# Second attention: three-pass query and value units, GpSimd pair sums of the query squares, and inverse query norms applied per logit row

## The diff under test

The nine query units and the two value units are split into high and low parts, as are the four latent tiles, and TensorE makes three passes for each product. ScalarE makes the high parts and VectorE the low parts, between the steps that they had before; four of VectorE's lie between the rounds of its selection. GpSimd adds the two squares of each head, and TensorE sums one tile for each head. The key latents are multiplied by the query gain once (`key_g`) in place of the queries, which stay unnormalised; the root of the norms is transposed so that the inverse norm of a query is one number for each row of the logits, and the softmax start multiplies by it and adds the bias in one operation, then takes the maximum in another. The value units are placed around the transposes and the first two heads' logits, and their six results lie in four PSUM banks in a new order. Two semaphores of other phases are replaced by others, with the same waits.

```diff
-IN_PARTS = {_name: {"mix_out": 0, "b_in": 5}.get(_name, _units) for _name, _units, *_ in PHASES}
+IN_PARTS = {_name: {"mix_out": 0}.get(_name, _units) for _name, _units, *_ in PHASES}
...
         relu = m3(2, TILE_W)
+        key_g = relu
...
             def up_q(j):
 
                 u = UNIT0["b_in"] + 5 + j
-                pe.wait_ge(slot_loaded[u % RING], (u // RING + 1) * 16)
+                pe.wait_ge(split_done, SPLIT0["b_in"] + 5 + j + 1)
                 for b in range(4):
                     if j == 0:
                         pe.wait_ge(acc_free, OUT0["b_in"] + 3 + b)
                     else:
                         pe.wait_ge(q_copied, 4 * j + b - 3)
                     for k in range(2):
-                        c0 = (2 * b + k) * P
-                        last = nc.tensor.matmul(ps[:, (b + 2) % 4, 0:SEQ], ring[:, u % RING, c0:c0 + P], lat[:, k, META:T],
-                                                start=k == 0, stop=k == 1)
+                        w, dst = slice((2 * b + k) * P, (2 * b + k + 1) * P), ps[:, (b + 2) % 4, 0:SEQ]
+                        nc.tensor.matmul(dst, w_hi[:, u % RING, w], o_hi[:, k, META:T], start=k == 0, stop=False)
+                        nc.tensor.matmul(dst, w_hi[:, u % RING, w], o_lo[:, k, META:T], start=False, stop=False)
+                        last = nc.tensor.matmul(dst, ring_lo[:, u % RING, w], o_hi[:, k, META:T], start=False, stop=k == 1)
                     if b < 3:
                         last.then_inc(part_mm, 1)
                 last.then_inc(unit_done, 1)
 
-            pe.wait_ge(lat_done, 2)
+            pe.wait_ge(lat_split, 2)
             up_q(0)
...
             def q_square_sum(hd):
 
-                for k in range(2):
-                    i = 2 * hd + k
-                    pe.wait_ge(qa_sq, i + 1)
-                    if i == 0:
-                        pe.wait_ge(lat_std, 3)
-                    nc.tensor.matmul(ps[0:HEADS, 4, 0:SEQ], q_mean[:, HEADS - 1 - hd:2 * HEADS - 1 - hd], sq[:, i % 8, 0:SEQ],
-                                     start=i == 0, stop=i == 2 * HEADS - 1).then_inc(qa_stat, 1)
+                pe.wait_ge(qa_pair, hd + 1)
+                if hd == 0:
+                    pe.wait_ge(lat_std, 3)
+                nc.tensor.matmul(ps[0:HEADS, 4, 0:SEQ], q_mean[:, HEADS - 1 - hd:2 * HEADS - 1 - hd], sq[:, 2 * hd % 8, 0:SEQ],
+                                 start=hd == 0, stop=hd == HEADS - 1).then_inc(qa_stat, 1)
...
+            def turn_roots():
+
+                pe.wait_ge(head_root, 3)
+                for t in range(2):
+                    last = nc.tensor.transpose(ps[:, 5, TILE_W + t * HEADS:TILE_W + (t + 1) * HEADS],
+                                               q_inv[0:HEADS, 0, t * P:(t + 1) * P], ident[0:HEADS, 0:HEADS])
+                last.then_inc(head_spread, 1)
+
+            def b_logit(hd):
+
+                if hd < 2:
+                    pe.wait_ge(qa_ready, 2)
+                    pe.wait_ge(q_copied, 35 + hd)
+                else:
+                    pe.wait_ge(b_soft_in, hd - 1)
+                for t, (c0, n) in enumerate(((0, TILE_1), (TILE_1, T))):
+                    for k in range(2):
+                        last = nc.tensor.matmul(ps[:, hd % 2, c0:c0 + n], q_abs[:, 2 * hd + k, t * P:(t + 1) * P], key_g[:, k, 0:n],
+                                                start=k == 0, stop=k == 1)
+                last.then_inc(b_logits, 1)
+
             u = UNIT0["b_in"] + 14
-            for k in range(2):
-                pe.wait_ge(slot_loaded[(u + k) % RING], ((u + k) // RING + 1) * 16)
+            pe.wait_ge(split_done, SPLIT0["b_in"] + 16)
+            pe.wait_ge(lat_split, 4)
             for c, (t0, n) in enumerate(CHUNKS):
                 for half in range(2):
                     i = 2 * c + half
+                    if i == 2:
+                        pe.wait_ge(relu_done, 8)
                     pe.wait_ge(q_copied, 36 + i - 3)
                     for k in range(2):
-                        last = nc.tensor.matmul(ps[0:n, (2 + i) % 4, :], lat[:, 2 + k, t0:t0 + n],
-                                                ring[:, (u + k) % RING, half * 512:(half + 1) * 512], start=k == 0, stop=k == 1)
+                        dst, w = ps[0:n, (2, 3, 6, 7, 2, 3)[i], :], slice(half * 512, (half + 1) * 512)
+                        x_hi, x_lo = o_hi[:, 2 + k, t0:t0 + n], o_lo[:, 2 + k, t0:t0 + n]
+                        nc.tensor.matmul(dst, x_hi, w_hi[:, (u + k) % RING, w], start=k == 0, stop=False)
+                        nc.tensor.matmul(dst, x_lo, w_hi[:, (u + k) % RING, w], start=False, stop=False)
+                        last = nc.tensor.matmul(dst, x_hi, ring_lo[:, (u + k) % RING, w], start=False, stop=k == 1)
                     if (c, half) == (2, 1):
                         last.then_inc(unit_done, 2)
                     else:
                         last.then_inc(part_mm, 1)
-
-            def spread_q(hd):
-
-                if hd == 0:
-                    pe.wait_ge(head_inverse, 3)
-                    pe.wait_ge(q_copied, 42)
-                if hd >= 2:
-                    pe.wait_ge(qa_ready, 2 * hd - 2)
-                nc.tensor.matmul(ps[:, 2 + hd % 2, 0:SEQ], ident[0:HEADS, hd:hd + 1].broadcast_to([HEADS, P]), q_inv[0:HEADS, 0, :],
-                                 start=True, stop=True).then_inc(head_spread, 1)
-
-            def b_logit(hd):
-
-                pe.wait_ge(qa_ready, 2 * hd + 2)
-                if hd >= 2:
-                    pe.wait_ge(b_soft_in, hd - 1)
-                for t, (c0, n) in enumerate(((0, TILE_1), (TILE_1, T))):
-                    for k in range(2):
-                        last = nc.tensor.matmul(ps[:, hd % 2, c0:c0 + n], q_abs[:, 2 * hd + k, t * P:(t + 1) * P], lat[:, 2 + k, 0:n],
-                                                start=k == 0, stop=k == 1)
-                last.then_inc(b_logits, 1)
+                    if i == 1:
+                        turn_roots()
+                    elif i in (2, 3):
+                        b_logit(i - 2)
 
             def b_value(hd):
                 pe.wait_ge(b_p_ready, hd + 1)
...
                 nc.tensor.transpose(ps[:, 5, 0:P], w[:, META:TILE_1], ident)
                 nc.tensor.transpose(ps[:, 5, P:2 * P], w[:, TILE_1 + META:TILE_1 + META + P], ident)
                 nc.tensor.transpose(ps[:, 5, 2 * P:3 * P], w[:, TILE_1 + META + P:TILE_W], ident).then_inc(b_turned, 1)
-                if hd + 4 < HEADS:
-                    spread_q(hd + 4)
                 if hd + 2 < HEADS:
                     b_logit(hd + 2)
                 pe.wait_ge(b_copied, 2 * hd + 2)
+                if hd == 0:
+                    pe.wait_ge(q_copied, 42)
                 pair = hd // 2
                 if hd % 2 == 0 and pair >= 2:
                     pe.wait_ge(o_ready, KD + pair - 1)
...
                 nc.tensor.matmul(o[:, 0:SEQ], v_b[:, 1, e], pb_1[:, hd % 2, 0:SEQ], start=False, stop=False)
                 nc.tensor.matmul(o[:, P:SEQ], v_b[:, 2, e], pb_1[:, hd % 2, SEQ:SEQ + P], start=False, stop=True).then_inc(b_o_mm, 1)
 
-            spread_q(0)
-            spread_q(1)
-            for hd in range(2):
-                b_logit(hd)
-                spread_q(hd + 2)
             for hd in range(HEADS):
...
+            def lat_low(k):
+
+                dve.wait_ge(hw_high, 2 * KD + k + 1)
+                c0 = META if k < 2 else 0
+                V_.tensor_tensor(o_lo[:, k, c0:T], lat[:, k, c0:T], o_hi[:, k, c0:T].bitcast(F32), ALU.subtract).then_inc(lat_split, 1)
+
             scale_lat(0)
             scale_lat(1)
             low("b_in", 3)
             scale_lat(2)
             low("b_in", 4)
+            low("b_in", 5)
...
             norm_lat(0)
             V_.tensor_tensor(k_idx[:, 0, :], result("b_in", 4, T), rstd[:, :], ALU.mult).then_inc(acc_free, 1)
+            lat_low(0)
+            lat_low(1)
+            low("b_in", 6)
...
+            low("b_in", 7)
+            low("b_in", 8)
...
                     link(V_.match_replace(sel[:, 0, a0:a1], top8[:, 0, 8 * t:8 * t + 8], sel[:, 0, a0:a1], TAKEN))
+                if r % 2:
+                    low("b_in", 9 + r // 2)
             V_.tensor_scalar(sel[:, 0, :], sel[:, 0, :], TAKEN / 2, NEG, ALU.is_gt, ALU.mult).then_inc(sel_ready, 1)
-
-            dve.wait_ge(head_root, 3)
-            V_.reciprocal(q_inv[0:HEADS, 0, :], q_inv[0:HEADS, 0, :]).then_inc(head_inverse, 1)
+            lat_low(2)
+            lat_low(3)
+            for c in range(13, 16):
+                low("b_in", c)
+
+            for k in range(2):
+                V_.tensor_scalar(key_g[:, k, 0:T], lat[:, 2 + k, :], g_b[:, 0, k:k + 1], None, ALU.mult).then_inc(qa_ready, 1)
 
             sb_ = small_b[:, 0, :]
-
-            def norm_q(hd):
-
-                dve.wait_ge(head_spread, HEADS + KD + hd + 1)
-                for k in range(2):
-                    x = q_abs[:, 2 * hd + k, :]
```

(108 more changed lines are left out.)

## The computation

```python
SEQ, N_META, D_MODEL = 256, 16, 1024
B_HEADS, B_Q_RANK, B_KV_RANK, B_VD = 16, 256, 256, 64
IDX_HEADS, IDX_DIM = 8, 64

def _dsa_attention(h, pos, cid, w_in, latent_norm, w_uq, q_norm, w_uv, rel_bias, k_sel):
    c_q, c_kv, k_idx, w_idx = jnp.split(
        h @ w_in, [B_Q_RANK, B_Q_RANK + B_KV_RANK, B_Q_RANK + B_KV_RANK + IDX_DIM], axis=-1)
    c_q = _rms_norm(c_q, latent_norm[0])
    c_kv = _rms_norm(c_kv, latent_norm[1])
    q_abs, q_idx = jnp.split(c_q @ w_uq, [B_HEADS * B_KV_RANK], axis=-1)
    q_abs = _rms_norm(q_abs.reshape(bsz, t, B_HEADS, B_KV_RANK), q_norm)
    k_idx = _rms_norm(k_idx)
    def block(qa, qi, wi, qpos):
        act = jax.nn.relu(jnp.einsum("bqhd,bsd->bqhs", qi, k_idx) * IDX_DIM ** -0.5)
        score = jnp.einsum("bqh,bqhs->bqs", wi, act).astype(jnp.float32)
        score = jnp.where(cid[None, :] <= cid_q[:, None], score, NEG_INF)
        _, sel = lax.top_k(score, k_sel)
        kv = gather(c_kv, sel)
        logits = (jnp.einsum("bqhr,bqkr->bqhk", qa, kv) * B_KV_RANK ** -0.5
                  + jnp.swapaxes(bias, -1, -2))
        p = jax.nn.softmax(jnp.where(valid[:, :, None, :], logits, NEG_INF), axis=-1)
        o_lat = jnp.einsum("bqhk,bqkr->bqhr", p, kv)
        return jnp.einsum("bqhr,hrd->bqhd", o_lat, w_uv)
```

## Baseline

| | before |
|---|---|
| time, median of 3 runs | 2317.75 us (2316.95 to 2321.81) |
| the profiled execution, time / span | 2315.23 us / 2313.4 us |
| TensorE matmul busy | 2227.4 us (96%) |
| VectorE busy | 1595.2 us (69%) |
| ScalarE busy | 1181.6 us (51%) |
| GpSimd busy | 300.5 us (13%) |
| granted TensorE clock, mean | 0.99 |

### Profiler output for the unedited kernel

How to read it: one execution, slowest core, us unless ns; L and a number is a source line. 1 busy time by engine, 2 the same in 40 slices (tenths; PEclk the granted TensorE clock), 3 DMA queues, 4 the chain that set the end, 5 groups by cost and what they waited for, 6 DMA issues and landing times.

```text
span 2313.4 us, 42912 instructions
## 1 busy us (share of the span) xinstructions
PE 2227.4 (96%) x15622; PEld 2038.4 (88%) x15622; DVE 1595.2 (69%) x2906; ACT 1181.6 (51%) x1724; POOL 300.5 (13%) x204
## 2 busy tenths in 40 slices
PE   7988999999998999999999999999999999999998
PEld 6887899999997788888899988699999998558998
DVE  6796579999869655555687655676667766366764
ACT  5455357777768655555534443544344444454443
POOL 5685100000018100000011000010010000201000
PEclk9999999999999999999999999799999999999999
DMA  5432555555652366666655643155565554204565
GB/s 162 141 110 83 169 161 187 184 184 187 182 174 83 124 187 189 188 185 189 209 172 172 183 154 94 35 159 174 173 187 172 172 183 152 82 1 129 184 183 176
DMA packets 107977, 359.58 MB, mean 155 GB/s; under 512 B 12992, under 2 KB 21568, under 8 KB 107760
## 3 DMA queue, kind: packets, MB, share of 16 engines
q1 hardware_dynamic: 105792, 354.04, 49.6%
q10 hardware_dynamic: 2096, 4.36, 0.5%
HBM read 356.22 MB, written 6.46 MB: 157 GB/s over the span
## 4 chain that ended last, share of the span: by engine, by line
PE 85%; DVE 8%; ACT 2%; POOL 2%; issue 1%; DMA 1%; SPq 0%; ACTq 0%; DVEq 0%; POOLq 0%
PE ps L545 19%; PE ps L547 19%; PE ps L546 19%; PE ps L851 15%; PE ps L783 2%; DVE big L1643 2%; DVE hot_keys L1634 1%; PE ps L1120 1%; PE ps L1195 1%; DVE ring_lo L436 1%; POOL ring_lo L436 1%; POOL slot_t L2497 1%; PE ps L1154 1%; ACT w_hi L430 1%; PE ps L1171 0%
## 5 line engine op out<-in xcount | busy, mean ns | idle before, releaser
L545 PE MATMUL ps<-hw_hi,w_hi 128*128 128x272 f32 (+1 forms) x3104 | 893.6, 288 | 17.0 <-DVE ring_lo L436 3.8
L430 ACT ACTIVATE w_hi<-ring 128x1024 fp32r<-128x1024 f32 x629 | 664.3, 1057 | 465.7 <-DMA ring<-in_ffn_in_dram 147.7
L436 DVE TENSOR_TENSOR ring_lo<-ring,w_hi 128x1024 fp32r<-128x1024 f32 x589 | 735.2, 1249 | 232.3 <-ACT w_hi L430 228.5
L547 PE MATMUL ps<-hw_hi,ring_lo 128*128 128x272 f32 (+1 forms) x3104 | 887.9, 286 | 0.0
L546 PE MATMUL ps<-hw_lo,w_hi 128*128 128x272 f32 (+1 forms) x3104 | 886.2, 285 | 0.0
L545 PEld LDWEIGHTS ps<-hw_hi,w_hi 128*128 128x128 f32 x3104 | 588.2, 190 | 30.3 <-issue 9.7
L547 PEld LDWEIGHTS ps<-hw_hi,ring_lo 128*128 128x128 f32 x3104 | 588.4, 190 | 0.0
L546 PEld LDWEIGHTS ps<-hw_lo,w_hi 128*128 128x128 f32 x3104 | 586.8, 189 | 0.3
L851 PE MATMUL ps<-w_hi,hid_parts 128*128 128x512 f32 x1024 | 280.8, 395 | 2.3 <-DVE hid_parts L1662 2.3
L851 PEld LDWEIGHTS ps<-w_hi,hid_parts 128*128 128x128 f32 x1024 | 192.1, 188 | 49.1 <-issue 2.5
L545 PE MATMUL ps<-gated_hi,w_hi 128*128 128x272 f32 (+1 forms) x704 | 201.8, 287 | 4.3 <-DVE big L1729 3.7
(11 more groups left out here) (429 smaller groups left out, 2534.5 us busy)
## 6 DMA issues: line engine op xcount, KB each, us to landing
ring<-in_ffn_in_dram SPq DMA_DIRECT2D x176, 512.0 KB, 3.6
ring<-in_down_dram SPq DMA_DIRECT2D x128, 512.0 KB, 3.6
ring<-in_up_dram SPq DMA_DIRECT2D x128, 512.0 KB, 3.6
ring<-in_ffn_out_dram SPq DMA_DIRECT2D x96, 512.0 KB, 3.7
ring<-in_a_in_dram SPq DMA_DIRECT2D x24, 512.0 KB, 3.6
ring<-in_xbc_dram SPq DMA_DIRECT2D x16, 512.0 KB, 3.6
ring<-in_conf_dram SPq DMA_DIRECT2D x16, 512.0 KB, 3.5
ring<-in_mix_out_dram SPq DMA_DIRECT2D x16, 512.0 KB, 3.6
```

The costliest lines, as they stand in the source:

```text
L430: nc.scalar.activation(w_hi[:, u % RING, :], ring[:, u % RING, :], ACT.Copy).then_inc(hi_done, 1)
L436: eng.tensor_tensor(ring_lo[:, u % RING, :], ring[:, u % RING, :], w_hi[:, u % RING, :].bitcast(F32), ALU.subtract).then_inc(split_done, 1)
L545: nc.tensor.matmul(bank_out, w_hi[:, b, w], hi(k0 + k), start=start and k == 0, stop=False)
L547: last = nc.tensor.matmul(bank_out, ring_lo[:, b, w], hi(k0 + k), start=False, stop=stop and k == m - 1)
```

## On the chip

The kernel needs nearly the same time, 0.31% less.

The changed kernel takes 2313.97 us (median of 20 runs, 2305.09 to 2320.16) against 2321.59 us for the kernel before, measured beside it (median of 20 runs, 2314.22 to 2333.71, and one of 4370.85 that the ratio leaves out). The ratio is 0.9969, 95% interval 0.9958 to 0.9980: 7.2 us faster (5 to 10; the two medians lie 7.6 apart), where 11.5 were forecast. The three runs of before known at the prediction had a median 3.8 us lower than all twenty, so 2306 misses by 8: 3.8 by that baseline and about 4 by the gain. The range ended at 2313.5.

A forecast was written before the change was run, and what follows sets the result against it. TensorE was taken to set the pace up to the heads, and a VectorE and TensorE loop after. Gains of 7 and 7 us less 2.5 made 11.5: 2306 us, range 2301 to 2313.5.

The forecast's parts named there:

- three passes and half the square sums take 16.5 us off TensorE: Second attention, up to the heads: query passes save 7.4 us, value passes 2, sixteen fewer square sums 7.1; not all shows.
- value units start 7 us earlier: Before the value units: queries end near 1997 rather than 2003.6, square sums near 2000 instead of 2007.15; 7 us gained.
- 1997 of the forecast: Expected end of the queries in the second attention, rather than 2003.6, with the last split landing near 1994.
- 7 us more until the first transposes: Value units to first transposes: first logits need three of six value parts, no inversion, spreading or query scaling; 7 us gained.
- The rival, VectorE's negation of 128x2 numbers held up behind GpSimd: Before the first transposes, in a follow-up's forecast: this wait idles TensorE about 2.4 us; no chance given.
- the loop gives 2.5 us back, 0.15 us a head: Loop over heads: spread saved, softmax start longer, so each head costs about 0.15 us more, 2.5 us in all.
- The spread: Loop over heads: TensorE loses one spread per head, 0.69 us, of which about 0.6 unoverlapped.
- The longer softmax start: Loop over heads: VectorE's fused add and maximum become four operations, about 0.75 us longer per head.

## Looking back

### Why the gain came, and why it was smaller than forecast

**Main cause.** The gain is 7.2 us (ratio 0.9969, 0.9958 to 0.9980). It came mainly because TensorE sums half as many tiles of squares, and because the heads wait for fewer steps after the queries: the profiles place 8.5 us in the attention, 6.5 before the value units, 4.7 between these and the first head, less 2.6 in the loop over heads. The first part is due to the pair sums on GpSimd. With sums part by part on TensorE and the three passes kept, the value units began 3.9 us later than in the changed kernel (ratio 0.9985); with the pair sums kept and the query units direct in float32 they began 0.4 us earlier, and the ratio was 0.9968, the same. Against the kernel before, the value units began 2.5 us earlier with the three passes but no pair sums, 6.9 with the pair sums but direct query units, and 6.5 with both. The second part comes, by the traces, from value units that share TensorE with the first logits and from logits that no longer wait for inversion, spread and scaling; it was not split further by a run.

**Step: three passes and half the square sums take 16.5 us off TensorE.** Near as a count: passes of 256 columns started 0.118 us apart, those of 512 about 0.23, but a query unit with its two sums took TensorE 4.0 us, where 2.8 and two sums of 0.44 give 3.7. With direct float32 a unit took 4.62 us, with all square sums 4.86. In four units, 15.95 us, TensorE was busy throughout and ScalarE 13.96. The savings on TensorE did not add, because it is not what the value units then waited for. The four splits inside the selection made VectorE end it 58.5 us after the last residual addition instead of 52.7, and GpSimd's four bias additions and last four pair sums followed on the path, for 10.3 us (2000.86 to 2011.17), until 69 us after that addition. With direct queries that tail was gone.

**Step: value units start 7 us earlier.** Measured 6.5, and in the main by the path that was forecast. VectorE's splits came 4.67 us apart (4.8 forecast); TensorE, at 4.0 us a unit, caught up with them at the last unit, where it waited 0.38 us. The queries ended about 65 us after the residual addition (1997 of the forecast is 65.8); from there to the value units, behind GpSimd, 4.4 us went by instead of 3.

**Step: 7 us more until the first transposes. This step failed.** Measured 4.7. The forecast charged the value parts and logits that precede the first transposes on TensorE, and put ScalarE's part at nothing. ScalarE was told to copy the fifth value part before the first exponentials, and its table load of 1.28 us stood behind that copy, so that TensorE idled 2.42 us, all of the 2.3 that are missing. With only this order turned round the first transposes followed the last value pass with no idle. The rival, VectorE's negation of 128x2 numbers held up behind GpSimd (4.08 us instead of 0.17), did not make the idle: with GpSimd's additions paced the negation took 0.17 us and the idle stayed at 2.42 us, as it did in all five profiles with the old order, whatever the negation took. With the new order and a negation of 4 us no kernel was profiled.

**Step: the loop gives 2.5 us back, 0.15 us a head.** The sum, 2.6, was near by luck, as two of its terms were off. The spread was worth 0.81 us a head, not 0.6: the kernel before shows it in its heads 12 and 13, with no spread left to do, which are 3.77 us apart instead of 4.58. The longer softmax start cost 0.77 us: with one fused operation and no norms the period was 3.77 instead of 4.54 us, and the kernel 2304.43 us. So full periods became 0.04 us shorter (0.5 in 11), and the two without spread 0.77 longer (1.5). The rest, 1.5 us, was in no term of the forecast and is the first period: after the 2.42 us of idle the granted clock of TensorE fell to 0.50, its lower level of 1.2 GHz, and the next head's logits took 2.98 us instead of 1.57.

```profile
1978.40:1982.00 3.60, 3.60 (x18) 3.57 (x18) 2.99 (x9) 2.48 (x6) 0.30 (x1) 0.53 0.02 5
2027.00:2029.60 2.60, 2.60 (x9) 1.66 (x8) 0.02 (x1) 0.30 (x1) 0.00 (x0) 0.50 0.36 147
```

These are windows of the changed kernel (stretch, length, busy time of TensorE, its weight loads, VectorE, ScalarE and GpSimd, granted clock, share and rate of DMA). All five kernels that idled 2.42 us, the changed one and four variants, lost 1.5 to 2.1 us in the first two periods. The two with ScalarE's order turned round had a first period of 4.54 and 4.53 us, but lost 2.8 and 2.3 us at the end of the loop and went into the output projection at the lower level: with GpSimd paced as well the clock was 0.53 from 2086 to 2096 us. So no run shows that the idle, once gone, gives back its clock. The other window, 1.7 us of lost clock, follows the index scores, where TensorE waited again and again for ScalarE. The profiles of before, of direct queries and of the order alone have full clock there. In the changed kernel the chain of waits runs through VectorE at that time, so that it did not lengthen the path.

**The clock over all runs.** The profiles' sum of 8.5 us leaves 3.0 of the forecast missing, 2.3 of it by the idle; the 1.3 us between 8.5 and the measured 7.2 lie within the interval. The runs point to the clock. In both kernels a run was 1.9 us longer for each 0.001 that its mean granted clock was lower. At the same mean clock the changed kernel was some 12 us faster (at 0.987 before took 2318.3 to 2319.9 us and the changed kernel 2305.1 to 2307.3), but its mean was 0.9838 (20 runs) against 0.9862 (15 runs of before), worth an estimated 4.5 us. How much of that lower clock the change itself brings is not shown. That 12 lies near the forecast 11.5 may be chance, as terms of the forecast were off.

**The range.** Its upper end, 2313.5, would have held the gain: 7.6 us below the baseline known then is 2310. The baseline moved from 2317.75 to 2321.59 us with more runs. A range around one median of three, whose members lay 4.9 us apart, had to be wider.

### What to carry to other kernels

When two changes lighten the same engine, ask which chain is next: here VectorE's selection, made longer by the very splits that the three passes need, and GpSimd's 10.3 us behind it made one of two savings worth nothing. Follow the in-order queue of every engine that the first item of a loop passes through; a copy and a table load ahead of the first exponential left TensorE idle for 2.4 us, and a low clock that cost 1.5 us followed. When an idle is removed, look for the low clock in the rest of the trace: here both kernels without the idle had it at the end of the loop. The last iterations of a loop often lack one step, as heads 12 and 13 here, and price it in the trace before anything is changed.

### What the runs showed of the hardware

VectorE and GpSimd held each other up. The timeline of the changed kernel, GpSimd and VectorE:

```profile
1991.54 0.73 POOL L2609 TENSOR_TENSOR sq<-sq 128x256 f32<-128x256 f32 x1 [0.40 <-ACT sq L2433]
...
1994.12 2.37 POOL L2609 TENSOR_TENSOR sq<-sq 128x256 f32<-128x256 f32 x2 [1.85 <-ACT sq L2433]
...
2003.27 3.40 POOL L2609 TENSOR_TENSOR sq<-sq 128x256 f32<-128x256 f32 x2
...
1993.98 1.22 DVE L438 TENSOR_TENSOR ring_lo<-ring,w_hi 128x1024 fp32r<-128x1024 f32 x1
...
2002.29 5.45 DVE L438 TENSOR_TENSOR ring_lo<-ring,w_hi 128x1024 fp32r<-128x1024 f32 x3
```

A pair sum took 0.73 us with no split beside it and 1.7 beside VectorE's row of splits. A split that began just ahead of GpSimd took 1.22 us, and the two pair sums that began beside it 2.37; in the row of three a split took 1.8. The Trainium skill, "SBUF — State Buffer", section "SBUF: two separate sides", says that of a VectorE operation in a two-port mode, or with two SBUF inputs against a GpSimd operation that reads SBUF, and that GpSimd operation the one that starts first has the shared port pair for its whole length and the other blocks; the rows of splits and pair sums agree. The negation behind GpSimd's row of additions waited 3.9 us in the changed kernel, the time of almost four additions of 1.04 us, but 0.8 us with direct queries and 0.3 us with the order alone: a short VectorE operation may wait for more than one addition, and how many differs from run to run.

ScalarE's table load at the first exponential took 1.28 us in every profile. The Trainium skill, "ScalarE activation tables: per-element evaluation and per-set limits", section "What a function is on this engine", gives 1283 ns between functions of different sets; the trace agrees.
